# Loading the first modulation part: 16 slabs in their own space, x behind them on one queue, lambda ahead

## The diff under test

The first modulation part leaves the plan of the ring. Its 16 slabs get a space of 64 KB for each partition in the region that the first block's projections use later, and a semaphore each; SP issues all 16 loads with no wait between them. x moves from GpSimd's queue to SP's: its first four chunks behind the 16 slabs, the other four behind the first two slabs of the first weight product, with a wait of its own where ACT and DVE come to chunk 4. On ACT lambda's two exponentials stand ahead of the copy of the modulation rows instead of behind it. The PE products of a slab are the same.

```diff
@@ -101,7 +101,6 @@
     def modulation(b, l, *parts):
         plan.extend(Linear(f"mod{b}_{l}_{i}", 4, [8] * 4, 2, "vector", "rows", False) for i in parts)
 
-    modulation(1, 0, 0)
     for l in range(2):
         n = TOK if l == 0 else S
         if l == 0:
@@ -225,6 +224,7 @@
         HS, O, CL = chunks(HF, KC), chunks(LF, KC), chunks(CL_, 8)
         CV, PM = SC[:, 0:4, :], SC[:, 4:8, :]
         TMP = chunks(TMP_, 2)
+        FIRST = view("first_slabs", R_1, 16 * SLAB * P)
         VALUES1, VALUES2 = [SC[:, i, :] for i in range(2)], [G[:, 22 + i, :] for i in range(2)]
         ROOT = [RS_[:, :], TMP_[:, 0:TOK]]
         VT = VT_[:, :].rearrange("p (t d) -> p t d", t=TT)
@@ -257,6 +257,8 @@
             return vec[:, bass.ds(at + NV * (layer % 2), n)]
 
 
+        first_landed = [sem(f"first_slab_landed{i}") for i in range(16)]
+        first_rows, x_rest_in = sem("first_mod_rows_done"), sem("x_rest_in")
         landed = [sem(f"slab_landed{i}") for i in range(RING)]
         slab_done = sem("slab_done")
         emptied = {"scalar": sem("banks_emptied_by_scalar"), "vector": sem("banks_emptied_by_vector")}
@@ -491,6 +493,10 @@
         @block.sync
         def _(sp):
             sp.dma_start(cvec[:, :], T["cvecs"]).then_inc(cvec_in, 16)
+            for k in range(16):
+                sp.dma_start(FIRST[:, k * SLAB * P:(k + 1) * SLAB * P],
+                             T["w_mod1_0_0"][k // 4, k % 4]).then_inc(first_landed[k], 16)
+            sp.dma_start(X[:, 0:4, :], T["x"][:, 0:4, :]).then_inc(x_in, 16)
             for L in ORDER:
                 w = T["w_" + L.source]
 
@@ -509,6 +515,8 @@
                             first = sum(L.tiles[:j]) * P
                             src = w[row, :, first:first + words]
                         sp.dma_start(raw[:, at.slot(j):at.slot(j) + words], src[:, 0:words]).then_inc(at.landed(j)[0], 16)
+                        if L.name == "ev_qk" and isinstance(n, int) and n == 1:
+                            sp.dma_start(X[:, 4:KC, :], T["x"][:, 4:KC, :]).then_inc(x_rest_in, 16)
 
                 turns(sp, L, load)
             sp.wait_ge(x_ready, X_READS + 40)
@@ -592,18 +600,22 @@
 
                 turns(pe, L, group)
 
+            def mod_products(name, k, slab):
+
+                b, (g, j) = MODS[name][0], divmod(k, 4)
+                for q in range(4):
+                    first = MOD_AT + MOD_ROWS * (8 * (int(name[0]) - 1) + 2 * j + q // 2) - 2 * g
+                    ins = pe.matmul(bank[b][32 * q:32 * q + MOD_ROWS, 0:256], padded[:, first:first + MOD_ROWS],
+                                    slab[:, 256 * q:256 * (q + 1)], start=(k == 0), stop=(k == 15))
+                return ins
+
             def mod_slab(name, k):
 
-                L, b = LIN["mod" + name], MODS[name][0]
+                L = LIN["mod" + name]
                 g, j = divmod(k, L.per)
                 at = At(L, g, g % L.step, None)
                 pe.wait_ge(*at.landed(j))
-                for q in range(4):
-                    first = MOD_AT + MOD_ROWS * (8 * (int(name[0]) - 1) + 2 * j + q // 2) - 2 * g
-                    ins = pe.matmul(bank[b][32 * q:32 * q + MOD_ROWS, 0:256], padded[:, first:first + MOD_ROWS],
-                                    raw[:, at.slot(j) + 256 * q:at.slot(j) + 256 * (q + 1)],
-                                    start=(k == 0), stop=(k == 15))
-                ins.then_inc(slab_done, 1)
+                mod_products(name, k, raw[:, at.slot(j):at.slot(j) + SLAB * P]).then_inc(slab_done, 1)
 
             def mod_rows(name, slabs=range(16)):
                 for k in slabs:
@@ -760,7 +772,10 @@
             pe.wait_ge(const_in, 16)
             pe.wait_ge(rows_clear, 1)
             pe.wait_ge(pick_ready, 1)
-            mod_rows("1_0_0")
+            for k in range(16):
+                pe.wait_ge(first_landed[k], 16)
+                ins = mod_products("1_0_0", k, FIRST[:, k * SLAB * P:(k + 1) * SLAB * P])
+            ins.then_inc(first_rows, 1)
             mod_turn("1_0_0")
             for l in range(2):
                 w = TOK if l == 0 else S
@@ -971,8 +986,11 @@
                 turned(L.groups - 1)
 
             def mod_copy(name):
-                L, (b, space, _) = LIN["mod" + name], MODS[name]
-                act.wait_ge(slab_done, At(L, 3, 1, None).full())
+                b, space, _ = MODS[name]
+                if name == "1_0_0":
+                    act.wait_ge(first_rows, 1)
+                else:
+                    act.wait_ge(slab_done, At(LIN["mod" + name], 3, 1, None).full())
                 nc.scalar.copy(space[:, 0:256], bank[b][:, 0:256]).then_inc(rows_copied, 1)
 
             def gated(name, k, gate, ns, beside=None):
@@ -1033,6 +1051,8 @@
                             act.wait_ge(x_ready, n["x"] + c + 1)
                         else:
                             act.wait_ge(t_ready, 1)
+                            if c == 4:
+                                act.wait_ge(x_rest_in, 16)
                         for s in mine:
                             cols = slice(s * S, s * S + S)
                             src = O[:, c, cols] if rooted else X[:, c, cols]
@@ -1149,13 +1169,13 @@
             act.wait_ge(padded_clear, 1)
             pairs = padded[:, MOD_AT:NPADDED].rearrange("p (k r) -> p k r", k=16)[:, :, 0:2]
             nc.scalar.activation(pairs, cvec[:, :].rearrange("p (k s) -> p k s", k=16), ACT.Silu).then_inc(silu_c, 1)
-            mod_copy("1_0_0")
             act.wait_ge(vec_in, 32)
             act.wait_ge(small_ready, 3)
             for l in range(2):
 
                 act.wait_ge(lam_ready, l + 1)
                 nc.scalar.activation(small[:, 6 + 2 * l:8 + 2 * l], small[:, 2 + 2 * l:4 + 2 * l], ACT.Exp).then_inc(lam_exp, 1)
+            mod_copy("1_0_0")
             for l in range(2):
                 w, ns = (TOK, 2) if l == 0 else (S, 1)
                 n["layer"] = l
@@ -1504,6 +1524,8 @@
                         else:
                             if before is not None:
                                 dve.wait_ge(x_ready, n["x"] + c + 1)
+                            elif c == 4:
+                                dve.wait_ge(x_rest_in, 16)
                             cols = slice((ns - 1) * S, ns * S)
                             ins = v.tensor_scalar(O[:, c, cols], X[:, c, cols], MDS[:, l, kind, c, ns - 1:ns],
                                                   MOD[:, k, shift + c, ns - 1:ns], ALU.mult, ALU.add)
@@ -1996,7 +2018,6 @@
             pool.dma_start(TMP_[:, 0:8 * HD], T["lam"]).then_inc(lam_in, 16)
             pool.dma_start(vec[:, 0:NV1], T["vecs1"][0]).then_inc(vec_in, 16)
             pool.dma_start(vec[:, NV:NV + NV1], T["vecs1"][1]).then_inc(vec_in, 16)
-            pool.dma_start(X[:, :, :], T["x"]).then_inc(x_in, 16)
             pool.wait_ge(h_ready, 1)
             pool.dma_start(MASKB, T["masks"][0]).then_inc(mask_in, 16)
             pool.dma_start(MASKC, T["masks"][1]).then_inc(mask_in, 16)
```

## The program it belongs to

```python
m = silu(c) @ ada_w[l] + ada_b[l]            # c of the latent stream, c_ctx of the context
shift, scale = m[0:1024], m[1024:2048]       # the first modulation part holds these two
h = x * (1 + scale) + shift                  # then h @ ev_w_in, the first weight product
...
lam = exp(sum(lam_q1 * lam_k1)) - exp(sum(lam_q2 * lam_k2)) + lam_init   # second block
```

## Where the time went without the edit

| | |
|---|---|
| time, median of 3 runs (lowest to highest) | 2772.2 us (2770.59 to 2775.67) |
| profiled execution: time, span | 2775.6 us, 2773.8 us |
| mean granted TensorE clock | 0.976 of full speed |
| busy, share of the span: PE, DVE, ACT | 93%, 58%, 45% |
| first matmul of a weight product (L552) starts | 46.52 us |
| transfers in the first 5 us, then from 5 to 10 us | 175 GB/s, 425 GB/s |

### One profiled run, no edit

How to read it: one execution, slowest core, us unless ns; L and a number is a source line. 1 busy time by engine, 2 the same in 40 slices (tenths; PEclk the granted TensorE clock), 3 DMA queues, 4 the chain that set the end, 5 groups by cost and what they waited for, 6 DMA issues and landing times.

```text
span 2773.8 us, 42538 instructions
## 1 busy us (share of the span) xinstructions
PE 2592.3 (93%) x16440; PEld 2155.2 (78%) x16440; DVE 1614.3 (58%) x2654; ACT 1238.0 (45%) x2287; POOL 210.2 (8%) x221
## 2 busy tenths in 40 slices
PE   5999999999989999999999998899998999987997
PEld 3855778888666899888876586688888999685997
DVE  2376465552477885669835763533326788764554
ACT  2345354432456664623345732422234544753543
POOL 3000100001000000332000001000002220000000
PEclk9999999999999999999999999899999999998999
DMA  7257322223256356423324434323245545445455
GB/s 259 91 190 273 108 68 98 96 88 99 77 162 202 132 183 172 146 99 114 114 91 142 144 99 135 123 98 98 84 124 148 169 154 173 154 136 200 167 176 143
DMA packets 115670, 383.61 MB, mean 138 GB/s; under 512 B 13312, under 2 KB 15360, under 8 KB 115392
## 3 DMA queue, kind: packets, MB, share of 16 engines
q1 hardware_dynamic: 113504, 374.41, 41.8%
q0 software_dynamic: 2016, 7.12, 0.8%
HBM read 380.43 MB, written 1.05 MB: 138 GB/s over the span
## 4 chain that ended last, share of the span: by engine, by line
PE 79%; DVE 11%; ACT 4%; DMA 4%; issue 1%; POOL 1%; SPq 0%; POOLq 0%; DVEq 0%; ACTq 0%
PE bank L552 22%; PE bank L554 22%; PE bank L553 22%; DVE conv_space L1857 3%; DMA ring<-in_w_mod 3%; DVE w_low L1450 2%; PE bank L676 2%; PE bank L603 2%; PE bank L686 2%; PE bank L627 2%; PE bank L701 1%; DVE smax L1614 1%; PE bank L699 1%; ACT w_high L928 1%; DVE rstd L1545 1%
## 5 line engine op out<-in xcount | busy, mean ns | idle before, releaser
L552 PE MATMUL bank<-h_high,w_high 128*128 128x256 f32 (+1 forms) x3104 | 1046.1, 337 | 62.5 <-DVE w_low L1450 39.1
L554 PE MATMUL bank<-h_high,w_low 128*128 128x256 f32 (+1 forms) x3104 | 1029.6, 332 | 0.0
L1450 DVE TENSOR_TENSOR w_low<-ring,w_high 128x1024 fp32r<-128x1024 f32 (+2 forms) x580 | 656.5, 1134 | 628.8 <-ACT w_high L928 627.0
L553 PE MATMUL bank<-h_low,w_high 128*128 128x256 f32 (+1 forms) x2976 | 985.7, 331 | 0.0
L552 PEld LDWEIGHTS bank<-h_high,w_high 128*128 128x128 f32 x3104 | 597.1, 192 | 129.7 <-issue 48.6
L928 ACT CAST w_high<-ring 128x1024 fp32r<-128x1024 f32 (+2 forms) x580 | 553.4, 957 | 287.4 <-DMA ring<-in_w_down 166.4
L554 PEld LDWEIGHTS bank<-h_high,w_low 128*128 128x128 f32 x3104 | 596.8, 192 | 54.0
L553 PEld LDWEIGHTS bank<-h_low,w_high 128*128 128x128 f32 x2976 | 572.3, 192 | 51.9 <-issue 0.7
L552 PE MATMUL bank<-f_high,w_high 128*128 128x256 f32 (+1 forms) x792 | 253.7, 320 | 3.8 <-DVE w_low L1450 3.8
L553 PE MATMUL bank<-f_low,w_high 128*128 128x256 f32 (+1 forms) x792 | 252.5, 319 | 0.0
L554 PE MATMUL bank<-f_high,w_low 128*128 128x256 f32 (+1 forms) x792 | 252.5, 319 | 0.0
(11 more groups left out here) (206 smaller groups left out, 2650.4 us busy)
## 6 DMA issues: line engine op xcount, KB each, us to landing
ring<-in_w_mod SPq DMA_DIRECT2D x192, 512.0 KB, 4.3
ring<-in_w_up SPq DMA_DIRECT2D x176, 512.0 KB, 3.4
ring<-in_w_down SPq DMA_DIRECT2D x72, 384.0 KB, 3.1
ring<-in_w_gate SPq DMA_DIRECT2D x48, 512.0 KB, 3.4
ring<-in_w_down SPq DMA_DIRECT2D x72, 320.0 KB, 3.0
ring<-in_w_k SPq DMA_DIRECT2D x32, 512.0 KB, 3.5
ring<-in_w_v SPq DMA_DIRECT2D x32, 512.0 KB, 3.4
ring<-in_w_mix SPq DMA_DIRECT2D x16, 512.0 KB, 4.2
```

The source lines that it names most:

```text
L552: pe.matmul(out, wh[:, cols], high, start=first, stop=False)
L553: pe.matmul(out, wh[:, cols], low, start=False, stop=False)
L554: ins = pe.matmul(out, wl[:, cols], high, start=False, stop=last)
L1450: v.tensor_tensor(wl[:, cols], raw[:, cols], wh[:, cols].bitcast(F32), ALU.subtract).then_inc(low_ready, 1)
```

## A guess before measuring

The first modulation part's arrival was taken to bound the first 47 us, PE the rest. Slabs used up 10 us earlier plus 1.1 us from lambda gave 11 us, so 2761 us, between 2756.5 and 2766.

## Timing with the edit

About level: a run takes 0.25% less time than it did.

| | before | after |
|---|---|---|
| time, median of 10 runs (lowest to highest) | 2775.44 us (2770.59 to 2780.73) | 2768.06 us (2765.07 to 2775.87) |
| ratio of the times | | 0.9975 (95%: 0.9963 to 0.9986) |
| profiled execution: time, span | 2775.6 us, 2773.8 us | 2770.96 us, 2769.2 us |
| PE ends the modulation rows | 36.64 us | 29.66 us |
| first matmul of a weight product starts | 46.52 us | 38.43 us |

The ratio is 6.9 us of 2775.44 (3.9 to 10.3). The kernel is faster by more than its uncertainty, and by less than the 11 us that were forecast. The median before stands 3.2 us above the one that the prediction began from, since seven more runs were added to its three.

The account below looks back on a forecast made before the run.

Parts of the forecast that it names:

- the 11 us that were forecast: Whole kernel: the predicted gain, from the last slab used up 10 us earlier plus 1.1 us from lambda ahead.
- The arrival of the first part bounds the start, and PE is the bound from the first product on: First 47 us: bound by the first modulation part's 16 slabs arriving; from the first product on everything only shifts.
- The change removes the waits for ring space and puts x behind the slabs: First modulation part: no load waits for one of four ring places, and x's 2 MB follow the slabs.
- the gap of 2.97 us ahead of the slab at 33.08: Late in the first modulation part: PE's idle time, cited among gaps that stay while slabs pass through the ring.
- The last slab lands near 25.6 us, 10 us earlier: End of modulation part: 8.39 MB slabs and 1.1 MB constants take 22.5 to 23 us plus start-up; used up near 26.7.
- Start-up was put at 2.5 us: Start of the kernel: some 2.5 us added to the transfer time of slabs and constants.
- Lambda ahead gives back 1.1 us: Behind the modulation rows: the storing addition no longer waits for lambda's exponentials and four small DVE operations, 1.1 us.
- Half of x lands about when modulation starts and hides: Behind the last slab: x's first 1 MB takes 2.5 us, landing about when modulation starts, 3.3 us after that slab.
- The way to the other side, constants held back by the deep queue until 25 us: Kernel start: PE waits for constants until 25 us, rows end at 43, time about 2778 us; slower given 0.03.
- The predicted 2761 us: Whole kernel: forecast time, between 2756.5 and 2766; faster by over 0.2% given 0.89.

## Looking back

### Why the prediction was right in its direction and too high in its size

**The main cause of the measured gain is that x's 2 MB no longer go ahead of the modulation slabs.** With x alone put behind the slabs on their queue, the ring of four kept, PE ended the modulation rows at 31.73 us instead of 36.64: 4.9 us. With the slabs alone issued at once, x left on GpSimd's queue, they ended at 34.70: 1.9 us. Both together gave 29.66: 7.0 us. All three had lambda ahead, which acts only after the rows' end. Lambda ahead of the copy of the rows gave 1.1 us more, and the first weight product started 8.1 us earlier (38.43 for 46.52). The time went from 2775.44 to 2768.06 us; by the ratio, 6.9 us (3.9 to 10.3).

Point by point:

- *The arrival of the first part bounds the start, and PE is the bound from the first product on.* Right. From the store of the columns to the first product both kernels take 7.1 us. What follows scatters by itself: the stretch from there to the end took 2730.8 us in one execution of the changed kernel and 2726.5 in another, 2727.3 before. The part of 8.1 us that a single pair of profiles misses (their spans differ by 4.6) lies in that scatter. The two measured gains, 6.9 us and, measured again, 6.1 (3.1 to 9.2), are both below 8.1 with 8.1 inside their intervals, so that a small part given back is not excluded.
- *The change removes the waits for ring space and puts x behind the slabs.* Both count, but the prediction gave neither its share, and it counted the gap of 2.97 us ahead of the slab at 33.08 with the ring's waits, though half of it is something else. Of that slab's 16 parts 15 had landed by 31.51 us and the last one at 33.04, just after a load of PE's instructions (30.07 to 31.00 us) that went over one DMA engine: about 1.5 of the 2.97 us, and the changed kernel has such a load too. The ring's waits were worth about 2 us of 7.0. The largest gap stood earlier, while x was on its way:

```profile
10.45 1.04 PE L603 MATMUL bank<-ring,cvec_padded 128*8 128x256 f32 x8 [0.58 <-DMA ring<-in_w_mod]
...
16.66 2.15 PE L603 MATMUL bank<-ring,cvec_padded 128*8 128x256 f32 x16 [5.16 <-DMA ring<-in_w_mod]
```

This slab is the fourth, for which the ring had room from the start. With the slabs all issued at once and x still on the second queue the gap stayed, at 4.96 us, so it was no ring wait. In the kernel before, from 11 to 16 us, x's queue (queue 0) took three quarters of the transfers with fewer packets than the slabs' queue, since most of its packets hold 16 KB and the slabs' 4 KB:

```profile
q0 software_dynamic: 111, 1.57, 74.4%
q1 hardware_dynamic: 140, 0.51, 25.0%
```

- *The last slab lands near 25.6 us, 10 us earlier.* This is the step that failed, in its size: it landed at 28.58, 7.0 us earlier than before (35.56). One term of the sum was too small and one was missing. Start-up was put at 2.5 us, with no row behind it. The DMA engine in the middle of the field had its part of the last slab in at 26.8 us; 9.5 MB at the 410 GB/s of this trace (512 KB in 1.28 us) are 23.1 us, so start-up took about 3.7 us, 1.2 more. (At the 423 GB/s that the prediction named, the sum would even have given a landing near 25; 25.6 is what 410 gives.) The first 5 us alone, at 161 GB/s, account for 3.0 of it. The other 1.8 us are the slowest of the 16 DMA engines, for which the sum had no term. That engine carried a load of PE's instructions at 24.8 us, and from the next slab on its parts landed about 1.5 us behind the field. With 64 PE instructions put ahead, the load came at 19.3 us and the first late slab moved from number 14 (counted from 0) to number 10, so the load is shown to be the cause. The 35.56 us of the kernel before contain such a late part as well (1.1 us behind the 15th), and the forecast 25.6 did not: the 10 us compared a landing with the late engine and one without. A second engine of the changed kernel was 0.6 us late from the first slab on; why is open, and it was not the last one in the end: another execution without it (the 16 parts of slab 13 landed within 0.7 us) had its last slab at 28.46 all the same.
- *Lambda ahead gives back 1.1 us.* Right: from the end of the rows to the store 2.76 us became 1.64, also with x put behind the slabs alone and with the slabs alone issued at once, both with lambda ahead. No run moved lambda by itself.
- *Half of x lands about when modulation starts and hides.* Right, with 0.8 us to spare: its last part landed at 31.07, DVE began at 31.87. Nor does it slow the slabs; with its issue held until the last slab was in, that slab landed at 28.65.
- *The way to the other side, constants held back by the deep queue until 25 us.* It didn't come: PE's last constant was ready at 8.27 instead of 7.55 us.
- *The predicted 2761 us.* It was 11 us below a median of three runs, 2772.2; ten runs of the same kernel have 2775.44. The measured ratio on 2772.2 would be 2765.3. So of the 7 us between 2761 and 2768.06, 3.2 are the starting value and about 4 the gain.

The measured times go the same way: against the kernel before, 0.9982 (0.9971 to 0.9994) with x behind the slabs and lambda ahead, 0.9990 (0.998 to 1.0, not told apart from no gain) with the slabs at once and lambda ahead, 0.9975 and, measured again, 0.9978 (0.9967 to 0.9989) with all. The intervals overlap, so that the division rests on the traces, one for each kernel, not on these. Four traces with x behind slabs issued at once (the change twice, once with x's issue held, once with 64 PE instructions ahead) have the rows' end within 0.3 us, from 29.46 to 29.73.

### What to carry to other kernels

Before giving a late load more buffers, look at what else moves at that time: a bulk transfer of large packets on another queue, not needed yet, can take most of the transfers from urgent loads in small packets (74% here), and an order on one queue costs no space. A gap ahead of a load is not a wait for buffer space until the landing times of its parts say so. When a last landing is forecast from bytes and a rate, add a term for the slowest of the DMA engines (1.8 us behind the middle one here), since the landing counts when the last of 16 parts is in. A gain of a few microseconds at the start of a program of 2770 us is read from the start's own trace; the rest of the span varies by 4 us with the same instructions.

### What the runs showed of the hardware that had not been expected

- Two queues shared the DMA engines by packets, not by bytes: in 5 us 104 packets of GpSimd's queue carried 1.57 MB and 121 of SP's 0.45 MB with the slabs issued at once, 111 and 140 packets 1.57 and 0.51 MB in the kernel before.
- After a load of 16 KB of PE's instructions, 1.07 us on one DMA engine, the last part of the slabs that followed landed 1.0 to 1.5 us behind the 15th in all seven traces, as long as the queue was full; with x held until the slabs were in, the next slabs had their last part within 0.1 us again. The place of the load went with PE's program (24.8 us, or 19.3 with 64 instructions ahead). The Trainium skill, "Runtime: NRT & Kernel Launch", section "Instruction fetch mechanics", says that instructions are refilled in blocks of 16 KiB by the sequencer's own DMA queue, at a cost that is mostly hidden. The size agrees; here the cost was not hidden, because PE waited for slabs whose parts stood behind it on that DMA engine.
- SP's issue of a slab took 0.4 to 0.7 us for the first eleven and 1.0 to 1.2 us for most later ones, x's first half 2.98 us behind them. With x held until the slabs had landed, the same issue took 0.33 us, so the length went with the loads that stood ahead. It cost nothing here, as the transfers went on at 405 to 414 GB/s from 5 to 35 us.
